# Modulation weights of FFN1 by tile of h, as the stationary side, with chunks 0 and 1 passing over each tile as it is made

**Profile.** One profiled execution on the slowest core, in us unless ns is written; L12 is line 12 of the kernel. 1 busy time (PEld: TensorE's weight loads), 2 busy tenths in 40 slices (PEclk: granted clock), 3 DMA queues, 4 the chain that ended last, 5 costly groups with the idle time before them and its releaser, 6 DMA issues.

```text
span 686.6 us, 8179 instructions; the slowest of 8 cores (678.6 to 686.6 us)
## 1 busy us (share of the span) xinstructions
PE 641.0 (93%) x3068; PEld 484.5 (71%) x3068; DVE 550.0 (80%) x820; ACT 250.7 (37%) x300; POOL 188.8 (28%) x262
## 2 busy tenths in 40 slices
PE   4799999999999999999999899999995994999994
PEld 0127888888888788888888689777874972666663
DVE  0348989999689899999996665777799577998875
ACT  1346234313211131312233335451401615877662
POOL 0000003999999999990000000000000000000000
PEclk9899999999999999999999999999998897999997
DMA  8995585669455765655663221331644349999970
GB/s 248 330 333 178 187 250 177 222 208 284 152 200 217 274 233 195 241 187 194 236 217 136 85 85 62 122 124 62 215 182 138 114 130 316 323 340 341 342 259 19
DMA packets 20630, 140.03 MB, mean 204 GB/s; under 512 B 2544, under 2 KB 2800, under 8 KB 5488
## 3 DMA queue, kind: packets, MB, share of 16 engines
q1 hardware_dynamic: 20592, 139.52, 60.1%
HBM read 138.61 MB, written 0.90 MB: 203 GB/s over the span
## 4 chain that ended last, share of the span: by engine, by line
PE 68%; DVE 15%; DMA 11%; issue 3%; ACT 2%; SPq 1%; DVEq 0%; ACTq 0%
PE acc L1374 26%; PE acc L1379 13%; PE acc L1730 5%; PE acc L1532 4%; DVE pn L774 4%; DMA late<-in_ada_pe 4%; DMA late_eighth<-in_down 3%; DMA raw<-in_down 3%; PE acc L1733 2%; PE acc L1412 2%; PE pn L1730 2%; PE pn L1532 2%; DVE wlo L977 2%; DMA raw<-in_up 2%; PE acc L1477 2%
## 5 line engine op out<-in xcount | busy, mean ns | idle before, releaser
L774 DVE SCALAR_TENSOR_TENSOR pn<-ada,c_row 128x1024 f32<-128x1024 f32 x144 | 183.3, 1273 | 3.2
L1374 PE MATMUL acc<-hl,whi 128*128 128x512 f32 x672 | 164.3, 397 | 0.0
L1374 PEld LDWEIGHTS acc<-hl,whi 128*128 128x128 f32 x672 | 126.7, 189 | 30.7
L498 ACT ACTIVATE whi<-raw 128x2048 fp32r<-128x2048 f32 (+2 forms) x48 | 81.1, 1692 | 58.0 <-DMA raw<-in_down 39.4
L977 DVE TENSOR_TENSOR wlo<-raw,whi 128x2048 fp32r<-128x2048 f32 (+2 forms) x41 | 84.1, 2052 | 11.0 <-ACT whi L498 8.6
L1379 PE MATMUL acc<-hl,wlo 128*128 128x512 f32 x336 | 85.6, 397 | 0.0
L1374 PE MATMUL acc<-hid,whi 128*128 128x512 f32 x308 | 74.5, 397 | 0.8 <-ACT whi L498 0.8
L1379 PEld LDWEIGHTS acc<-hl,wlo 128*128 128x128 f32 x336 | 63.3, 188 | 15.4
L498 ACT ACTIVATE hid<-h 128x512 fp32r<-128x512 f32 x22 | 13.9, 633 | 154.1 <-DVE h L1001 154.1
L1374 PEld LDWEIGHTS acc<-hid,whi 128*128 128x128 f32 x308 | 58.0, 189 | 15.3 <-ACT whi L498 1.3
L1532 PE MATMUL acc<-whi,hl 128*128 128x512 f32 x128 | 40.7, 399 | 1.4 <-DVE prod L1111 0.6
(11 more groups left out here) (362 smaller groups left out, 1069.6 us busy)
## 6 DMA issues: line engine op xcount, KB each, us to landing
ada<-in_ada SPq DMA_DIRECT2D x36, 1024.0 KB, 6.2
raw<-in_up SPq DMA_DIRECT2D x30, 1024.0 KB, 8.5
raw<-in_down SPq DMA_DIRECT2D x16, 704.0 KB, 6.5
raw<-in_proj SPq DMA_DIRECT2D x8, 1024.0 KB, 4.9
late<-in_up SPq DMA_DIRECT2D x8, 1024.0 KB, 21.0
ada_pe<-in_ada_pe SPq DMA_DIRECT2D x4, 1024.0 KB, 12.4
late<-in_ada_pe SPq DMA_DIRECT2D x4, 1024.0 KB, 28.4
more<-in_up SPq DMA_DIRECT2D x4, 1024.0 KB, 16.7
```

Of the source, the lines that this page charges most:

```text
L498: return fn(out, in_, ACT.Copy, scale=scale)
L774: ins = stt(out=junk, in0=ada[i % 2][:, k], scalar=1.0, in1=c_row[:, c], op0=ALU.mult, op1=ALU.mult, accum_out=mod[:, ADA_DVE[2 * i + k], ...
L1374: mm(bank(n), w_of(whi[c % HI], t), rhs[:, t, part], start=(t == 0 and part == 0), stop=False)
```

**Starting point.**

- median of 3 runs: 690.26 us
- the profiled execution, its own time: 688.42 us
- span of its slowest core (core 6): 686.6 us
- spans of the 8 cores: 678.6 to 686.6 us
- granted TensorE clock, mean by core: 0.969 to 0.980
- PE busy: 641.0 us (93%)
- DVE busy: 550.0 us (80%)
- ACT busy: 250.7 us (37%)
- POOL busy: 188.8 us (28%)
- chain that ended last, by engine: PE 68%, DVE 15%, DMA 11%, issue 3%, ACT 2%
- transfers over the span: 140.03 MB, mean 204 GB/s

**Task.**

```python
mod = silu(c) @ w_ada + b_ada                      # c: one row per sequence; w_ada: 1024 x 9*1024
sh1, sc1, g1, sh2, sc2, g2, sh3, sc3, g3 = split(mod, 9)
h = rmsnorm(x, norm_ffn1) * (1.0 + sc1) + sh1      # 1024 features
a, b = split(h @ ffn1_w_in, 2)                     # D_FF = 2816
x = x + 0.5 * g1 * ((silu(a) * b) @ ffn1_w_out)
```

**Change tried.** The weights of SH1 and SC1 are laid out by tile of h: one block of 1 MB holds both vectors' weights for one of the 8 tiles. They become the stationary side (128 x 128) and `silu(c)` the moving side (2 columns), so that the results come as columns, with no copy and no transposes. x and x_g are loaded first, x in four parts. Chunks 0 and 1 of FFN1 pass over each tile of h as soon as it is made, chunk 0's and chunk 1's weights being loaded between the first blocks; a third buffer holds the high part of chunk 2. The 8 columns of the second sequence are scaled and shifted tile by tile.

```diff
-    room = up + [DT - 2] * DT + up + [DT - 2 if m <= ADA_LAST else 0 for m in range(DT)]
+    room = [0] + up[1:] + [DT - 2] * DT + up + [DT - 2 if m <= ADA_LAST else 0 for m in range(DT)]
...
             sp.dma_start(prm[:], a["prm"]).then_inc(prm_in, 16)
+            sp.dma_start(x_g[:], a["x_g"].rearrange("p (t n) -> p t n", t=DT)).then_inc(x_g_in, 16)
+            xs = a["x"].rearrange("p (t n) -> p t n", t=DT)
             for i in range(4):
+                sp.dma_start(x[:, 2 * i:2 * i + 2], xs[:, 2 * i:2 * i + 2]).then_inc(x_in[i], 16)
+            load_ada_pe(0)
+            load_chunk(0)
+            load_ada_pe(1)
+            load_chunk(1)
+            for i in range(2, DT):
                 load_ada_pe(i)
-            sp.dma_start(x[:], a["x"].rearrange("p (t n) -> p t n", t=DT)).then_inc(x_in, 16)
-            sp.dma_start(x_g[:], a["x_g"].rearrange("p (t n) -> p t n", t=DT)).then_inc(x_in, 16)
-            for i in range(4, 2 * ADA_BLOCKS):
-                load_ada_pe(i)
-            load_chunk(0)
-            load_chunk(1)
+            load_chunk(2)
...
+            def mod_tile(t):
+
+                dve.wait_ge(mod_done, t + 1)
+                to = mod[:, 0:2 * DT].rearrange("p (s t) c -> p s t c", s=2)[:, :, t]
+                bias = prmv("bias")[:, 0:2 * DT].rearrange("p (s t) -> p s t", s=2)[:, :, t].unsqueeze(2).broadcast_to([P, 2, NC_])
+                tt(to, pn[:, t % 2, 0:2 * NC_].rearrange("p (s c) -> p s c", s=2), bias, ALU.add).then_inc(mod_read, 1)
+                dve.wait_ge(mod_read, t + 1)
+                st.step(v.tensor_scalar(mod[:, SC1 + t], mod[:, SC1 + t], 1.0, prmv("gain")[:, t:t + 1], ALU.add, ALU.mult))
...
+            for t in range(2):
+                mod_tile(t)
+                scale_tile(t)
+            for t in range(2):
+                lo_tile(t)
+            split_lo(0)
+            for t in range(2, DT):
+                mod_tile(t)
+                scale_tile(t)
+                if t > 2:
+                    lo_tile(t - 1)
+            lo_tile(DT - 1)
...
+            for c in range(1, EARLY):
+                split_lo(c)
...
+            def early(t, *chunks):
+
+                for part, made in enumerate((h_hi_ready, h_lo_ready)):
+                    pe.wait_ge(made, t + 1)
+                    for c in chunks:
+                        if part == 0 and t == 0:
+                            pe.wait_ge(hi_ready, c + 1)
                         for s in range(2):
-                            mm(bank(s), up_w(s)(whi[0], t), hl[:, t, part], start=(t == 0 and part == 0), stop=False)
+                            mm(bank(2 * c + s), up_w(s)(high(c), t), hl[:, t, part], start=(t == 0 and part == 0), stop=False)
...
+            def ada_tile(t):
+                pe.wait_ge(ada_pe_in[t], 16)
+                if t >= 2:
+                    pe.wait_ge(mod_read, t - 1)
+                for s in range(2):
+                    for k in range(DT):
+                        at = P * (2 * k + s)
+                        ins = mm(pn[:, t % 2, NC_ * s:NC_ * (s + 1)], ada_pe[t][:, at:at + P], cs[:, k], start=(k == 0), stop=(k == DT - 1))
+                ins.then_inc(mod_done, 1)
+
             mean_square(1, range(4))
+            ada_tile(0)
             spread_factor(1, range(4))
+            ada_tile(1)
+            early(0, 0)
+            early(1, 0)
+            early(0, 1)
+            early(1, 1)
+            ada_tile(2)
+            early_lo(0, 0, 1)
+            for t in range(2, DT - 1):
+                ada_tile(t + 1)
+                early(t, 0, 1)
+            early_lo(0, *range(2, DT - 1))
+            early(DT - 1, 0, 1)
+            early_lo(0, DT - 1)
+            early_lo(1, *range(DT))
```

More of the change, by code:

```diff
@@ L48 @@
 UNITS = 2 * HT + DT
-ADA_PE = list(range(SC1, SC1 + DT)) + list(range(SH1, SH1 + DT))
-ADA_BLOCKS = len(ADA_PE) // 4
+ADA_PE = list(range(SH1, SH1 + DT)) + list(range(SC1, SC1 + DT))
+PIPED, EARLY = 2, 3
 ADA_DVE = [m for m in range(MOD_TILES) if m not in ADA_PE]
@@ L128, in build @@
         h_g = sb("h_g", [P, DT, GB])
+        ada_pe0, = overlay([("ada_pe0", [P, SLOT], F32)])
         cst = sb("cst", [P, CST_N])
@@ L138, in build @@
         hid_o, = overlay([("hid_o", [P, FT, 2, OS], F32R)])
+        ada_pe_et = overlay([(f"ada_pe{i}", [P, SLOT], F32) for i in (1, 2)])
         et = sb("et", [P, 2, NT, P])
@@ L191, in build @@
         sq, ssq = tmp, h32[0]
+        rstd, nts = h32[0], (h32[1], tmp[0])
         nt_ring = h32[1]
-        ada_pe = overlay([(f"ada_pe{i}", [P, SLOT], F32) for i in range(4)]) + late_slots
-        _, nt = overlay([("ada_pe_", [P, 2, SLOT], F32), ("nt", [P, DT, TOK], F32)])
+        ada_pe = [ada_pe0] + ada_pe_et + overlay([(f"ada_pe{i}", [P, SLOT], F32) for i in range(3, DT)])
         ut, kt, vt, u4, prod, rot = overlay([("ut", [P, 4, 512], F32), ("kt", [P, 4, 512], F32), ("vt", [P, 4, 512], F32),
@@ L211, in build @@
         hid = sb("hid", [P, HT, 2, TOK], F32R)
-        whi_late = [whi_c, whi[1], whi[0], whi_v]
+        whi_late = [whi_c, whi[0], whi[1], whi_v]
         whi_out = whi_late[0:3] + [whi_out3]
-        fam = et[:].rearrange("p r t n -> p (r t n)")
         sig = sig_
@@ L218, in build @@
         ht = [res_rows[:, 2 * P * s:2 * P * (s + 1)] for s in range(2, 4)]
-        mod_rows = fam[0:NC_, 0:P * len(ADA_PE)]
         acc = [ctx.enter_context(nc.psum_tensor(f"acc{s}", [P, 2, 512], F32)) for s in range(3)]
@@ L243, in build @@
         xo = x[:, :, 0:OS]
-        prm_in, c_in, x_in, lc_in, cst_in, bb_in, s0_in = (sem(n) for n in ("prm_in", "c_in", "x_in", "lc_in", "cst_in", "bb_in", "s0_in"))
+        prm_in, c_in, x_g_in, lc_in, cst_in, bb_in, s0_in = (sem(n) for n in ("prm_in", "c_in", "x_g_in", "lc_in", "cst_in", "bb_in", "s0_in"))
+        x_in = [sem(f"x_in{i}") for i in range(4)]
         raw_in = [sem(f"raw_in{s}") for s in range(10)]
-        ada_in, ada_pe_in = [sem(f"ada_in{s}") for s in range(2)], [sem(f"ada_pe_in{i}") for i in range(2 * ADA_BLOCKS)]
-        ada_done, c_ready, cs_ready, mod_rows_done, mod_rows_ready, mod_rows_act, mod_pe_ready = (sem(n) for n in (
-            "ada_done", "c_ready", "cs_ready", "mod_rows_done", "mod_rows_ready", "mod_rows_act", "mod_pe_ready"))
+        ada_in, ada_pe_in = [sem(f"ada_in{s}") for s in range(2)], [sem(f"ada_pe_in{i}") for i in range(DT)]
+        ada_done, c_ready, cs_ready, mod_done, mod_read, rstd_ready = (sem(n) for n in (
+            "ada_done", "c_ready", "cs_ready", "mod_done", "mod_read", "rstd_ready"))
         hi_ready, lo_ready, hi_first, lo_first = (sem(n) for n in ("hi_ready", "lo_ready", "hi_first", "lo_first"))
@@ L312, in high @@
             if c < PROJ:
-                return whi[c % HI]
-            return {PU: whi_u, PU + 1: whi[0], PK: whi[1], PK + 1: whi[0], PV: whi[1], PV + 1: whi[0]}[c]
+                return (whi + [whi_u])[c] if c < EARLY else whi[(c - EARLY) % HI]
+            return {PU: whi_u, PU + 1: whi[1], PK: whi[0], PK + 1: whi[1], PV: whi[0], PV + 1: whi[1]}[c]
         def high_before(c):
-            return {PU + 1: PROJ - 2, PK: PROJ - 1, PK + 1: PU + 1, PV: PK, PV + 1: PK + 1}[c] if c >= PROJ else c - HI
+            return {PU + 1: PROJ - 2, PK: PROJ - 1, PK + 1: PU + 1, PV: PK, PV + 1: PK + 1}[c] if c >= PROJ else (c - EARLY if c < EARLY + HI else c - HI)
         def nth(c):
@@ L391, in _ @@
             sp.dma_start(prm[:], a["prm"]).then_inc(prm_in, 16)
+            sp.dma_start(x_g[:], a["x_g"].rearrange("p (t n) -> p t n", t=DT)).then_inc(x_g_in, 16)
+            xs = a["x"].rearrange("p (t n) -> p t n", t=DT)
             for i in range(4):
-                load_ada_pe(i)
-            sp.dma_start(x[:], a["x"].rearrange("p (t n) -> p t n", t=DT)).then_inc(x_in, 16)
-            sp.dma_start(x_g[:], a["x_g"].rearrange("p (t n) -> p t n", t=DT)).then_inc(x_in, 16)
-            for i in range(4, 2 * ADA_BLOCKS):
-                load_ada_pe(i)
-            load_chunk(0)
-            load_chunk(1)
+                sp.dma_start(x[:, 2 * i:2 * i + 2], xs[:, 2 * i:2 * i + 2]).then_inc(x_in[i], 16)
[4 more added lines that the diff above has]
+            for i in range(2, DT):
+                load_ada_pe(i)
+            load_chunk(2)
             sp.dma_start(c_row[:], a["c"].rearrange("p (c k) -> p c k", c=NC_)).then_inc(c_in, 16)
-            load_chunk(2)
             sp.dma_start(lc[:], a["s5_c"].rearrange("p (t r c) -> p t r c", t=NT, r=2)).then_inc(lc_in, 16)
@@ L503, in split_hi @@
                     act.wait_ge(turned, 8)
-                elif c >= HI:
+                elif c >= EARLY:
                     act.wait_ge(*used(high_before(c)))
@@ L528, in norm_root, with hi_group @@
                 act.wait_ge(ms_ready, n)
-                fn(rms[:, tiles], pn1[:, HALF + tiles.start:HALF + tiles.stop], ACT.Sqrt, bias=eps_t[:]).then_inc(root_ready, 1)
-            def hi_group(j):
-                act.wait_ge(hs_ready, j + 1)
```

(123 more changed lines are left out.)

**Estimate beforehand.** The prediction took transfers, then TensorE, to bound the start, so that the beginning of FFN1's chunk 2 counts. Its terms, -2.5 (earlier chunk 2), +3 (slow first stretch) and +1 (VectorE), sum to about +1.5: 691.5 us, range 681 to 706.

**Outcome.** Change in run time: +5.3%.

The changed kernel takes 726.65 us, median of 4 runs (724.62 to 729.05), against 690.24 us for the kernel before: ratio 1.0527, 95% interval 1.0502 to 1.0552. It is 36.4 us slower. The profiled execution took 729.05 us, with a span of 727.0 us on core 7. The mean span of the cores is 719.1 us in the four runs (32 spans); in the profiled run it is 720.0 us, against 683.4 for the kernel before.

The account below looks back on a forecast made before the run.

Parts of the forecast that it names:

- A tile of modulation costs 3.9 us, 32 records at 0.12 us: Modulation on TensorE: 16 products per tile, two records each, go by their weights at 0.12 us, so 3.9 us.
- A slow first stretch costs 3 us: Start of the kernel: 3 us counted against the change, since TensorE's clock was low after pauses in earlier rows.
- the strongest way to slower: Start: narrow tiles keep the clock low, 2.3 us more a tile, about 1.6 for its eight matmuls; over 705 us.
- the other terms (2.5 off, 1 on): Chunk 2 of FFN1 begins 2 to 3 us sooner, counted as -2.5; VectorE's later modulation products add 1 us.
- the likeliest case: Whole kernel: the point forecast of 691.5 us, about +1.5 us; within 1% had chance 0.43, slower by over 1% 0.35.
- From tile 1 on TensorE has more work than the transfers and never waits: Start: after tile 1 at about 26 us, six tiles (23.5 us) and chunks (22.5) outlast transfers of 3 us a tile.
- Chunk 2 could begin at 72 us: FFN1: chunk 2 begins at 72 us instead of 74.68, 2 to 3 us sooner, with matmuls end to end behind it.
- VectorE begins its own products 8 us later, which costs 1 us, and the rest is absorbed: VectorE's modulation products start about 8 us later; 6.5 idle us at 160 to 180 absorb most, 1 us is counted.

**Why the prediction was wrong.**

I forecast 691.5 us, with 681 to 706 as the range; it took 726.65 us, ratio 1.0527 (1.0502 to 1.0552).

**The main cause.** The new modulation products stream 2 columns against 128x128 weights, and with them TensorE's clock was at its lower level, 1.2 GHz, for most of the start: six of the eight tiles took 6.6 us each, and the matmuls of FFN1's chunks 0 and 1 that stand between them were slowed with them. With nothing changed but the columns, 128 in place of 2, a tile of 32 records took 3.7 us instead of 6.8, and eight matmuls 1.9 instead of 4.0. Chunk 2 of FFN1 began at 82.6 us instead of 107.9, and the mean span of the cores fell from 719.1 to 694.1 us: 25.0 of the 36.4 us. With VectorE's order put right as well it fell to 686.3 us, 7.8 less, and the kernel before, measured beside it, had 682.4. Of the last 3.9 us, 2.3 are longer waits of TensorE in FFN1 for VectorE or for weights.

The Trainium skill, page "TensorE: Matmul & The Clock Gate", section "Part 1: The HAM clock gate", states that the throttled level is the default and that activity releases it. This case's traces agree: with 128 columns the first tile took 6.5 us and the second 3.7. The busy share that a profile prints does not tell the level, though: in a row of 224 records of 2 columns without a pause PE was busy without a break for 47.8 us, and each took 0.213 us, the pace of the lower level.

**Step by step.**

- *A tile of modulation costs 3.9 us, 32 records at 0.12 us.* Right for the upper level: the one tile that had it wholly took 3.52 us, the third had it for a part and took 4.5. Six of eight had the lower level. My price came from four one-column products that stood between wide ones, so that the clock was up for a reason of their neighbours'. The price of an operation was read where its surroundings paid for the clock.
- *A slow first stretch costs 3 us.* This is the term that failed. The slow stretch is most of the time from 18 to 98 us, and it costs 25 us. I had the mechanism, as the strongest way to slower, with 2.3 us more for a tile and 1.6 for its eight matmuls; measured were 2.7 (6.63 less 3.9) and 2.1. I gave it as "over 705 us", and did not add it up: 3.9 us at each of eight tiles is 31 us, which by the other terms (2.5 off, 1 on) makes about 720 us, while my range ended at 706. I left it out of the likeliest case, with nothing in the trace behind that choice: no row there shows a stretch of narrow products alone.
- *From tile 1 on TensorE has more work than the transfers and never waits.* It does have more work, but it waits. The low half of a tile of h stands in VectorE's order behind the modulation and the scaling of the next tile, and so is made only when TensorE has finished that next tile. At the lower clock the slow matmuls hide all but 0.3 us of this for a tile; at the upper clock it is 1.3 us, at each of five tiles. With 128 columns and the low half made first these waits were gone, and chunk 2 began at 74.4 us, for 82.6 without that order. These two together explain the start: 25.3 us of clock and 8.2 of order make 33.5, and chunk 2 had moved by 33.4. The split is the one of this order of mending; the new order alone, with 2 columns, was not run.
- *Chunk 2 could begin at 72 us.* Even with both faults mended it began at 74.4 us, no sooner than in the kernel before (74.5 by the same view). The saving was not there: in that run the norm's chain ended at 16.1 us, the first tile ran almost wholly at the lower level (6.2 us), so that the second ended at 27.8 us where I had 26, and the two first tiles of h cost 1.9 us of waiting.
- *VectorE begins its own products 8 us later, which costs 1 us, and the rest is absorbed.* They began 45 us later in the changed kernel (106.9 us for 61.6), and still 12.7 later with the start mended. TensorE's waits in FFN1 for VectorE or for weights grew from 2.8 to 5.0 us on average over the cores. With the start mended the mean span was still 3.9 us longer than that of the kernel before: 2.3 of these are such waits, 0.7 is the start, 0.9 is open. VectorE spends the early stretch on tiles of h and weights instead of its own products, which then stand closer together; that this makes the waits is my reading of its order, and no run tried it alone.

**What to carry to other kernels.**

Count the columns that a product streams before making its larger operand the stationary one: here rows of products with 2 columns left TensorE at its lower clock for most of 80 us, and took the wide matmuls between them down with them. Repeating the columns up to 128 cost nothing here (a tile took 3.73 us, and 3.71 us with 2 columns at the same upper level) and nearly halved the time of a tile. Read a duration together with the clock of its neighbours: 0.12 us for a record between wide products was 0.21 us in a row of its own. When a chain goes through two engines tile by tile, write down each engine's order and see that no half of tile t stands behind a wait for tile t+1; and do not expect an earlier start to reach the end while another engine, here VectorE with 144 products of its own, has less room than before.

**What the hardware showed that I had not expected.**

- The granted clock in the profile's windows reads 1.00 at the very start, before its first change, and is not to be believed there: from 20 to 25 us of the changed kernel it reads 1.00 while a tile takes 6.8 us, the same as at 0.50 later. With all tiles in one row it read 1.00 through 47.8 us at the pace of the lower level. Durations tell the level, the column does not.
- PE was busy in 5.00 of 5.00 us, from 70 to 75 us, with 25 records of 2 columns, at a granted clock of 0.50.
